# The first gate and up tiles of the channel mixer computed from x and from the output projection apart

## The edit

The first gate and up tiles no longer use `H2`. With both gains multiplied beforehand, gate = r3 * (W(g x) + r2 * W(g2 out)), where r2 and r3 are the factors of the two norms per token. ScalarE and VectorE make the high and low parts of g x (`XG`) and g2 out (`GO`) during the output projection jobs. TensorE runs 96 matmuls for the first pair in place of 48; the sum of squares for r2 comes after the first 24 of them. The second gate and up pair takes over the tile-by-tile use of `H2`. VectorE joins the two partial results (`combined`). The low part of the fourth gate and up weight unit moves from GpSimd to VectorE, in the stretch where `H2` is made. The squares of `X1` are added in two halves. In round 1 the residual's transposes now come after the second pair and right before the first down projection.

```diff
+            def part_of_first(which, bank, hi_o, lo_o, hi_made, lo_made_, last):
+                u = UNIT["gu", which]
+                o, n = (0, W) if which == 0 else (1, OWN)
+                pe.wait_ge(*lo_made(u))
+                for k in range(KD):
+                    pe.wait_ge(S[hi_made], k + 1)
+                    pe.wait_ge(S[lo_made_], k + 1)
+                    m = three(bank[:, 0:n], unit_hi(u, k * P, P), unit_lo(u, k * P, P), at_r(hi_o + k * W + o, n), at_r(lo_o + k * W + o, n),
+                              k == 0, k == KD - 1)
...
-                        pe.wait_ge(S["x1_sq_added"], 1)
-                        mm(banks[0][:, 0:W], ones, at(SQ2, W), start=True, stop=True).then_inc(S["x1_sum"], 1)
+                        for half in range(2):
+                            pe.wait_ge(S["x1_sq_added"], half + 1)
+                            m = mm(banks[0][:, 0:W], ones, at(SQ2 + 4 * half * W, W), start=half == 0, stop=half == 1)
+                        m.then_inc(S["x1_sum"], 1)
...
             for p in range(FK):
                 if p == 0:
-                    first_gate_and_up()
+                    part_of_first(0, banks[4], XG_HI, XG_LO, "xg_hi", "xg_lo", False)
+                    sum_of_out()
+                    pe.wait_ge(S["job_read"], N_ATT + NX)
+                    part_of_first(0, banks[1], GO_HI, GO_LO, "go_hi", "go_lo", True)
+                    part_of_first(1, banks[5], XG_HI, XG_LO, "xg_hi", "xg_lo", False)
+                    part_of_first(1, banks[2], GO_HI, GO_LO, "go_hi", "go_lo", True)
+                    continue
+                if p == 1:
+                    second_gate_and_up()
                     first_residual()
                 else:
                     gate_and_up(p)
-                    down(p - 1)
+                down(p - 1)
...
+                act.wait_ge(S["both_gains"], 1)
+                activate(at_r(GO_HI + n * W, W), at(OUTT + n * W, W), ACT.Copy, scale=col("both_gains", n)).then_inc(S["go_hi"], 1)
+                if n < NX - 1:
+                    act.wait_ge(S["x_res"], 16)
+                    for kk in (n,) if n < NX - 2 else (n, n + 1):
+                        activate(at_r(XG_HI + kk * W, W), at(X1 + kk * W, W), ACT.Copy, scale=col("ffn_pre", kk)).then_inc(S["xg_hi"], 1)
+            split_to(U_FFN + BACK[1])
             act.wait_ge(S["out_sum"], 1)
             root_of(at(R2, W), banks[3][:, 0:W], D).then_inc(S["out_root"], 1)
-            split_to(U_FFN + BACK[1])
...
+                if u % 2 == U_BACK % 2 and 1 <= n < NX:
+                    rest_of_go(n - 1)
+                    rest_of_xg(n - 1)
+
+            rest_of_go(NX - 2)
+            rest_of_xg(NX - 2)
+            rest_of_xg(NX - 1)
+            rest_of_go(NX - 1)
+            lo_of(U_FFN + BACK[1] - 1)
             r2, r3 = at(R2, W), at(R2 + W, W)
             dve.wait_ge(S["out_root"], 1)
             chained(nc.vector.reciprocal(r2, r2))
...
+            def combined(which):
+                p1, p2 = (bank[:, 0:(W, OWN)[which]] for bank in (banks[4 + which], banks[1 + which]))
+                to = at((GATE, UP)[which], (W, OWN)[which])
+                dve.wait_ge(*weights_used(UNIT["gu", which]))
+                chained(tt(to, p2, r2[:, which:which + (W, OWN)[which]], ALU.mult))
+                tt(to, to, p1, ALU.add).then_inc(S["combined"], 1)
 
             for n in range(NX):
                 out = at(OUTT + n * W, W)
                 stt(out, out, col("mix_post", n), r2, ALU.mult, ALU.mult).then_inc(S["out_scaled"], 1)
                 if n >= 2:
                     rest_of_h2(n - 2)
+                if n == 6:
+                    added_squares(0)
             rest_of_h2(NX - 2)
+            lo_of(U_FFN + BACK[1])
             rest_of_h2(NX - 1)
+            added_squares(1)
...
             for p in range(FK):
                 if p == 0:
-                    added_squares()
-                    lo_of(U_FFN + BACK[1] - 1)
+                    combined(0)
+                    combined(1)
+                    dve.wait_ge(S["combined"], 2)
                     second_root()
```

More of the change, by code:

```diff
@@ L68 @@
 NPARAM = _c
+PC["both_gains"] = _c
 CONSTS = 5 * P + 2 * CH + 2
@@ L105, in lo_on_vector @@
     kind, i, _ = UNITS[u]
-    return kind == "down" or (kind, i) in (("conv", 2), ("conv", X0 + 4), ("z", 2), ("z", 4), ("z", 6)) or U_BACK + BACK[1] + 1 <= u < U_FFN + BACK[1]
+    return kind == "down" or (kind, i) in (("conv", 2), ("conv", X0 + 4), ("z", 2), ("z", 4), ("z", 6)) or U_BACK + BACK[1] + 1 <= u <= U_FFN + BACK[1]
 JOBS = [("conv", t, p) for p in range(3) for t in range(2)]
@@ L175, in encoder @@
         CB = take(2 * W)
-        CONST, ONES, PRM = take(CONSTS), take(P), take(NPARAM)
+        CONST, ONES, PRM = take(CONSTS), take(P), take(NPARAM + KD)
         EX, DT = take(480), take(2 * TILES * SH)
@@ L255, in encoder @@
         X1, OUTT, H2_HI, H2_LO = (X_REGION + i * KD * W for i in range(4))
+        XG_HI, XG_LO, GO_HI, GO_LO = W_RAW, W_RAW + KD * W, W_RAW + 2 * KD * W, BTOK
+        assert GO_HI + KD * W <= W_LO + FRONT[1] * 1024
         SQ2, R2 = RAW[0], ACC[0] + 2 * W
@@ L285, in encoder @@
             bias_added q_ready s_done s_biased p_exp p_scaled pt_done pt_out o_done o_out edge_read edge_turned
-            out_squared out_sq_added out_sum out_root x_res out_scaled x1_ready x1_squared x1_sq_added x1_sum x1_root h2_hi h2_lo x1_turned x1_out
+            both_gains xg_hi xg_lo go_hi go_lo combined out_squared out_sq_added out_sum out_root x_res out_scaled x1_ready x1_squared x1_sq_added x1_sum x1_root h2_hi h2_lo x1_turned x1_out
             gate_conv gelu_done f_ready f_hi f_lo gain_in d_squared d_total d_root d_half y_scaled y_out y_last y_saved
@@ L833, in _, with sum_of_out @@
                 out_part(n, (KD, OUT_TILES)[n] if n < 2 else 0, 12)
[L835 to L838, removed]
+            def sum_of_out():
+                pe.wait_ge(S["out_sq_added"], 1)
+                mm(banks[3][:, 0:W], ones, at(SQ2, W), start=True, stop=False)
+                pe.wait_ge(S["out_squared"], NX)
+                mm(banks[3][:, 0:W], ones, at(SQ2 + (NX - 1) * W, W), start=False, stop=True).then_inc(S["out_sum"], 1)
+            def part_of_first(which, bank, hi_o, lo_o, hi_made, lo_made_, last):
[7 more added lines that the diff above has]
+                              k == 0, k == KD - 1)
+                if last:
+                    m.then_inc(S["weights_used"], 1)
             def first_residual():
+                pe.wait_ge(S["combined"], 2)
                 for i in (1, 0):
@@ L847, in first_residual, with second_gate_and_up @@
                     m.then_inc(S["x1_turned"], 1)
-            def first_gate_and_up():
-                units = UNIT["gu", 0], UNIT["gu", 1]
-                outs, ends = (banks[4][:, 0:W], banks[5][:, 0:OWN]), ((0, W), (1, OWN))
+            def second_gate_and_up():
+                units = UNIT["gu", 2], UNIT["gu", 3]
+                outs, ends = (banks[6][:, 0:W], banks[7][:, 0:OWN]), ((0, W), (1, OWN))
                 for u in units:
@@ L1209, in _ @@
                 act.sem_inc(S["job_read"], 1)
+                act.wait_ge(S["both_gains"], 1)
[5 more added lines that the diff above has]
+            split_to(U_FFN + BACK[1])
             act.wait_ge(S["out_sum"], 1)
             root_of(at(R2, W), banks[3][:, 0:W], D).then_inc(S["out_root"], 1)
-            split_to(U_FFN + BACK[1])
             for n in range(NX):
+                if n == 5:
+                    split_to(U_FFN + BACK[1] + 1)
                 act.wait_ge(S["x1_ready"], n + 1)
@@ L1593, in _, with rest_of_xg, rest_of_go @@
             mix_rest(11)
+            nc.vector.tensor_tensor(col("both_gains", 0, KD), col("mix_post", 0, KD), col("ffn_pre", 0, KD), ALU.mult).then_inc(S["both_gains"], 1)
+            def rest_of_xg(n):
+                dve.wait_ge(S["xg_hi"], n + 1)
+                stt(at_r(XG_LO + n * W, W), at(X1 + n * W, W), col("ffn_pre", n), at_r(XG_HI + n * W, W).bitcast(F), ALU.mult, ALU.subtract
+                    ).then_inc(S["xg_lo"], 1)
+            def rest_of_go(n):
+                dve.wait_ge(S["go_hi"], n + 1)
+                stt(at_r(GO_LO + n * W, W), at(OUTT + n * W, W), col("both_gains", n), at_r(GO_HI + n * W, W).bitcast(F), ALU.mult, ALU.subtract
+                    ).then_inc(S["go_lo"], 1)
             for u in range(U_BACK + BACK[1] + 1, U_FFN + BACK[1] - 1):
@@ L1615, in rest_of_h2, with added_squares @@
                     ).then_inc(S["h2_lo"], 1)
+            def added_squares(half):
+                first = SQ2 + 4 * half * W
+                dve.wait_ge(S["x1_squared"], 4 * half + 4)
+                chained(tt(at(first, 2 * W), at(first, 2 * W), at(first + 2 * W, 2 * W), ALU.add))
+                tt(at(first, W), at(first, W), at(first + W, W), ALU.add).then_inc(S["x1_sq_added"], 1)
+            def combined(which):
[4 more added lines that the diff above has]
```

(5 more changed lines are left out.)

## What the kernel has to compute

```python
def encoder_layer(x, ...):
    ...
    mix = jnp.concatenate([attn, ssd], axis=-1) @ w_out
    x = x + rms_norm(mix, norm_mix_post)
    h = rms_norm(x, norm_ffn_pre)
    gate = depthwise_conv(h @ w_gate, ffn_conv_w, ffn_conv_b)
    f = (jax.nn.gelu(gate, approximate=True) * (h @ w_up)) @ w_down
    return x + rms_norm(f, norm_ffn_post)
```

## The kernel as it stood

| | before |
|---|---|
| median of 3 executions | 690.61 us (690.09 to 693.12) |
| profiled execution | 690.66 us, slowest core's span 688.9 us (all cores 681.7 to 688.9) |
| PE busy | 611.5 us (89%) |
| DVE busy | 513.3 us (75%) |
| ACT busy | 294.3 us (43%) |
| POOL busy | 250.5 us (36%) |
| chain that ended last, by engine | PE 47%, DVE 32%, issue 7%, ACT 7%, DMA 4%, POOL 2% |

### Its profile

One profiled execution on the slowest core, in us unless ns is written; L12 is line 12 of the kernel. 1 busy time (PEld: TensorE's weight loads), 2 busy tenths in 40 slices (PEclk: granted clock), 3 DMA queues, 4 the chain that ended last, 5 costly groups with the idle time before them and its releaser, 6 DMA issues.

```text
span 688.9 us, 10324 instructions; the slowest of 8 cores (681.7 to 688.9 us)
## 1 busy us (share of the span) xinstructions
PE 611.5 (89%) x3996; PEld 546.3 (79%) x3996; DVE 513.3 (75%) x825; ACT 294.3 (43%) x519; POOL 250.5 (36%) x138
## 2 busy tenths in 40 slices
PE   1499899899997999998878986896889999999994
PEld 0289798799996999998854355896789999999993
DVE  1895965767867669669766666658888888888885
ACT  4533353433333343245345456455444444444433
POOL 2541412511421421413156233104255555555551
PEclk9999999999999999999999996898999999999998
DMA  8500112401113112112224223373345566655541
GB/s 230 178 31 1 61 62 78 119 31 52 62 52 76 37 52 71 43 52 93 91 85 126 74 71 115 98 211 98 122 156 181 178 178 173 184 181 181 183 153 61
DMA packets 29024, 73.75 MB, mean 107 GB/s; under 512 B 2544, under 2 KB 13616, under 8 KB 28976
## 3 DMA queue, kind: packets, MB, share of 16 engines
q1 hardware_dynamic: 25868, 70.96, 34.0%
q10 hardware_dynamic: 3108, 2.13, 1.1%
HBM read 72.00 MB, written 1.08 MB: 106 GB/s over the span
## 4 chain that ended last, share of the span: by engine, by line
PE 47%; DVE 32%; issue 7%; ACT 7%; DMA 4%; POOL 2%; SPq 1%; ACTq 0%; DVEq 0%; POOLq 0%
PE bank L501 11%; PE bank L503 11%; PE bank L502 11%; DVE working L1658 4%; DVE normalised_rounded L1268 4%; ACT normalised_rounded L937 3%; DVE working_rounded L1666 2%; DVE working L1293 2%; DMA weights<-w_proj 2%; DVE inputs L1280 2%; DVE working L1659 2%; PE bank L654 2%; DMA inputs<-x 1%; DVE working L1660 1%; PE bank L678 1%
## 5 line engine op out<-in xcount | busy, mean ns | idle before, releaser
L501 PE MATMUL bank<-normalised_rounded,weights_rounded 128*128 128x344 f32 (+4 forms) x480 | 158.8, 331 | 12.2 <-POOL weights_rounded L1697 5.1
L503 PE MATMUL bank<-normalised_rounded,weights_rounded 128*128 128x344 f32 (+4 forms) x480 | 154.9, 323 | 0.0
L502 PE MATMUL bank<-normalised_rounded,weights_rounded 128*128 128x344 f32 (+4 forms) x480 | 154.8, 323 | 0.0
L1697 POOL TENSOR_TENSOR normalised_rounded<-normalised,normalised_rounded 128x1024 fp32r<-128x1024 f32 (+1 forms) x45 | 106.7, 2374 | 108.5 <-ACT normalised_rounded L937 108.5
L1697 POOL TENSOR_TENSOR weights_rounded<-weights,weights_rounded 128x1024 fp32r<-128x1024 f32 x27 | 68.2, 2527 | 123.2 <-ACT weights_rounded L937 123.2
L501 PEld LDWEIGHTS bank<-normalised_rounded,weights_rounded 128*128 128x128 f32 x480 | 93.2, 194 | 17.4 <-issue 6.3
L501 PE MATMUL bank<-inputs_rounded,normalised_rounded 128*128 128x258 f32 (+1 forms) x336 | 97.2, 289 | 1.7 <-POOL normalised_rounded L1697 1.5
L937 ACT CAST normalised_rounded<-normalised 128x1024 fp32r<-128x1024 f32 (+1 forms) x82 | 81.8, 1003 | 38.9 <-PE bank L503 38.0
L502 PEld LDWEIGHTS bank<-normalised_rounded,weights_rounded 128*128 128x128 f32 x480 | 93.4, 194 | 2.8
L503 PEld LDWEIGHTS bank<-normalised_rounded,weights_rounded 128*128 128x128 f32 x480 | 93.1, 194 | 2.7
L503 PE MATMUL bank<-inputs_rounded,normalised_rounded 128*128 128x258 f32 (+1 forms) x336 | 94.5, 281 | 0.0
(11 more groups left out here) (232 smaller groups left out, 1200.8 us busy)
## 6 DMA issues: line engine op xcount, KB each, us to landing
normalised<-w_gu SPq DMA_DIRECT2D x44, 512.0 KB, 4.6
weights<-w_proj SPq DMA_DIRECT2D x32, 512.0 KB, 3.5
normalised<-w_down_rows SPq DMA_DIRECT2D x22, 512.0 KB, 3.5
normalised<-w_out_tiles SPq DMA_DIRECT2D x16, 384.0 KB, 4.1
inputs<-x SPq DMA_DIRECT2D x6, 688.0 KB, 12.4
working<-bias SPq DMA_DIRECT2D x16, 240.0 KB
working<-sums_by_head ACTq DMA_DIRECT2D x6, 346.7 KB
inputs<-x SPq DMA_DIRECT2D x1, 1032.0 KB, 6.1
```

The costliest lines, as they stand in the source:

```text
L501: mm(out, hi_w, hi, start=first, stop=False)
L502: mm(out, hi_w, lo, start=False, stop=False)
L503: return mm(out, lo_w, hi, start=False, stop=last)
L1697: tt(unit_lo(u), unit_raw(u), unit_hi(u).bitcast(F), ALU.subtract).then_inc(S["lo_pool"], 1)
```

## A guess before measuring

It took VectorE's chain up to the first down projection as the bound, with TensorE busy from about 510 us; +2.0, +0.9, +0.1 and -1.7 gave +1.3 us, none won back later: 692.0 us, range 687.0 to 696.0.

## On the chip

The edit cost 1.2% of the run time.

The kernel after takes 699.67 us (median of 4, 699.36 to 701.17), the one before 691.62 us (median of 4). The ratio is 1.0123 with a 95% interval of 1.0102 to 1.0144: 7 to 10 us slower. The forecast was 692.0 us. The experiments' ratios are to the kernel before as it ran together with them, 691.30 us (median of 12). Times and ratios leave out executions in which the cores of one die ran clearly longer at a lower granted clock; two milder cases, in which only two cores did so (706.28 us in the second experiment, 702.20 us in the third), are in and widen those two intervals.

A forecast was written before the change was run, and what follows sets the result against it.

The forecast's parts named there:

- What sets the end: Output projection's end to first down projection: VectorE, nearly never idle, sets the end; TensorE has no work bound; sum +1.3 us.
- +0.9 and +0.1 for VectorE's own added work: Between the reciprocals: a 1.2 us weight unit partly filling a 0.3 us wait, +0.9; four joining operations during a wait, +0.1.
- The first reciprocal +2.0 us later: After the output projection: sum behind 24 matmuls, four low parts and a weight unit on VectorE ahead of the reciprocal, +2.0 us.
- -1.7 us for the conversion ahead of the first down projection: Ahead of the first down projection: conversion at 1.22 us, not 2.49 beside GpSimd, with a short ScalarE wait gone, -1.7 us.
- Nothing won back later: After the first down projection: TensorE's work is the same, second pair already done; next weight units come as late, no gain.
- The feared way to slower: Output jobs: weight parts half a microsecond late in each of eight, plus new GpSimd collisions, 697 us; slower by over 0.5%: 0.20.
- +1.3 forecast: At the first down projection: the summed delay of all terms on VectorE's chain, +1.3 us.

The follow-up runs named there:

- the second experiment: Changed kernel with the two matmuls of the sum of squares of X1 ahead of the second pair's 48, fourth unit's low part left late; ratio 1.0124 to the kernel before.
- the third: Changed kernel with 50 more matmuls, whose results nobody reads, behind the first pair to hold up TensorE's clock; ratio 1.0087 to the kernel before.

## Afterwards

### Why the prediction was wrong

The prediction was 692.0 us with 687.0 to 696.0 as its range; the kernel took 699.67 us. The main cause is one semaphore wait: TensorE may not begin the second gate and up pair before VectorE has made the low part of the fourth weight unit, and the change placed that conversion near the end of the making of h2. With that unit's conversion done early instead (ScalarE's cast and VectorE's low part moved, every operation otherwise the same), the kernel took 693.87 us, and the stretch from the end of the output projection to the third round shrank from 49.3 to 43.7 us (42.4 before the change).

Point by point:

- **What sets the end: VectorE's chain between the output projection and the first down projection, TensorE having nothing binding there.** Right for the kernel before, wrong for the kernel after, and this is the step that failed. I let the second sum of squares follow as soon as the squares were added, and priced the stretch between the reciprocals of the two norms at +1.0 us: +0.9 for one more weight conversion on VectorE and +0.1 for the four joining operations. It grew by 6.5 us. VectorE had the squares at 490.2 and idled 6.0 us until the next reciprocal at 497.8, because the sum sat in TensorE's queue behind 42 matmuls that could begin only at 488.9. Before the change the sum stood behind 42 matmuls as well, but these could begin 5.9 us behind the last output tile's copy and not 18.5. With the sum alone moved ahead of the pair, only 0.9 of the 6.9 us in the stretch came back, as the residual's transposes and the first down projection still stood behind the late pair. With 50 matmuls whose results nobody reads put into TensorE's gap, its clock stayed full and 2.2 us of the 6.5 came back, so about a third of them is TensorE at half its clock (1.2 of 2.4 GHz; 7.4 us for those 42 matmuls in place of 5.2), fallen while it waited 6.1 us. The Trainium skill's page "TensorE: Matmul & The Clock Gate", section "Part 1: The HAM clock gate", describes the same two levels, with the lower one after idling; the trace agrees, with 0.50 granted from 488 to 492. I also wrote that VectorE was nearly never idle between the output projection and the first down projection; in the kernel before it idled 4.3 of those 27.6 us, mostly where it waited for the first root (1.8).
- **+0.9 and +0.1 for VectorE's own added work.** The right size once the wait was gone: with the conversion early, the reciprocals stood 17.6 us apart, against 16.7 before. Up to the end of the squares it was +1.1, from there to the reciprocal -0.2: the joins took the place of a conversion that had stood there. The errors of the two terms nearly cancelled.
- **The first reciprocal +2.0 us later.** It was +2.4 us: 4.33 us behind the last output tile's copy in place of 1.97. TensorE's 24 matmuls and the sum behind them held it: VectorE had ended its conversion at 474.1 and waited 0.6 us for the root. With this sum ahead of the 24 matmuls and the conversion behind the reciprocal, on top of the early conversion of the fourth unit, it stood 2.5 us behind the copy, but the stretch shrank by only 0.4 to 0.5 us, as the moved conversion had to be done before the second reciprocal.
- **-1.7 us for the conversion ahead of the first down projection, no longer beside GpSimd.** It was -1.8: from the second reciprocal to the low part of f 6.7 us in place of 8.5, with the conversion itself 1.23 us in place of 2.49 and a wait of 0.6 us for ScalarE's cast gone. The Trainium skill's page "SBUF — State Buffer", section "Who interferes with whom", says that a VectorE instruction with two SBUF inputs contends with a GpSimd instruction that reads SBUF; the trace agrees, with the same operation 2.49 us beside a GpSimd subtraction (489.17 to 491.55 in the kernel before) and 1.23 us alone.
- **Nothing won back later.** Right: the next two rounds took 15.1 us against 15.3, the rest of the core 178.0 against 177.6, together 0.2 longer.
- **The feared way to slower, two more operations of ScalarE and VectorE in every output job.** It did not happen: from the first output tile's copy to the last it took 27.6 to 28.3 us, against 27.4 to 28.0 before. The loss came from another side.

Apart from the failed step the sum held closely: with the conversion early, the low part of f that the first down projection waits for came 1.5 us later than before, against +1.3 forecast (+2.4, +0.9 and -1.8 for +2.0, +1.0 and -1.7). What follows it shows why the change gained nothing here even with its order mended. TensorE got 48 more matmuls and did the second pair sooner, but the first down projection stands next in its queue and waits for VectorE and ScalarE: 5.2 us there with the conversion early, against 0.8 us in the kernel before. The idle time was moved from one side of a pair to the other, and the chain up to the first down projection, mostly VectorE's, got 1.5 us longer.

What stays open: 7.3 us are found behind the last output tile's copy in the mean of the cores, and the runs say 7 to 10. In the two profiled executions the slowest cores' spans differ by 8.8 us; 7.2 lie behind that copy and 1.6 ahead of it, and as much already ahead of the first output tile's copy (442.7 against 441.1). The cores reach that stretch at times 7 us apart in either kernel, so this part may be the spread; one profile of each kernel can't show it.

### What to carry to other kernels

When work moves into a gap of an engine, ask for each instruction that is now queued behind it what it was waiting for, and where its own inputs come from: here a short matmul that closes a norm stood behind 42 others, and a wait at the head of their loop for all its operands made the whole loop as late as the latest of them. Making that operand earlier gave 5.6 us; moving the short matmul alone gave 0.9, as other work stood behind the same loop. Price a queue with its waits in program order, not only the engine that was busy before. And before filling an idle engine, ask whether what its queue holds next is then ready; here it was not, and a wait of 5.2 us appeared at the first down projection.

### What the runs showed of the hardware

- In the kernel after TensorE had ended its last matmul at 482.8; the granted clock was full in the window 484 to 486, 0.74 in 486 to 488, 0.50 until 492, 0.56 in 492 to 494 and full again in 494 to 496, with matmuls since 488.9. The price was 2.2 us on top of one wait of 6.1: with the gap filled by matmuls that nobody reads, the clock stayed at 1.00 and the stretch was 2.2 us shorter.
- Two more ScalarE operations of 0.5 us and two more of VectorE of 0.5 us in each output job of about 4.3 us cost nothing that can be seen, while TensorE ran without a gap (5.00 us busy in each 5 us from 445 to 470).
- Eight cores with the same program and no exchange reached the same point at times 7 us apart, and from there to the end they took 220.0 to 220.2 us before the change and 226.5 to 227.7 after it. In both profiles the slowest core is one that was latest ahead of the changed stretch. Where the 7 us come from no run here shows.
